# LayerNorms and gated residuals worked inside their PSUM banks, epsilon as a summed column, and another order of GpSimd's work

## The chip, the cores and the metric

One core of a Trainium2 chip (trn2) runs the whole program in one launch. The metric is the device time of an execution in microseconds, the median of the runs shown. The profile is of one execution more, taken by the hardware profiler. TensorE does the matrix products, VectorE and ScalarE work on tiles in SBUF (128 partitions) and on the eight PSUM banks (128 partitions x 512 fp32 numbers each) into which TensorE writes, GpSimd does elementwise work beside them, and SyncE's queue loads the weights.

## The reference, cut to what matters

All in fp32; x is 256 tokens of 1024. Two post-norm layers come first (i = 0 with differential attention, i = 1 with dilated attention over three window patterns), six LayerNorms in all, then a second block of two pre-norm layers with gates from a condition vector:

```python
def layer_norm(x, g, b):
    mu = jnp.mean(x, -1, keepdims=True)
    var = jnp.mean(jnp.square(x - mu), -1, keepdims=True)
    return (x - mu) * lax.rsqrt(var + LN_EPS) * g + b

# first block, for i in range(2)
h = mixer_i(x)
x = layer_norm(ALPHA * x + h, ln_g[i, 0], ln_b[i, 0])
x = layer_norm(ALPHA * x + memory_cross_attention(x, mem, ...), ln_g[i, 1], ln_b[i, 1])
x = layer_norm(ALPHA * x + conv_glu(x, ...), ln_g[i, 2], ln_b[i, 2])

# second block, for i in range(2); modulate(h, sh, s) = h * (1 + s) + sh
def rmsnorm(x, g):
    return x * lax.rsqrt(jnp.mean(x * x, axis=-1, keepdims=True) + EPS) * g
sh1, s1, g1, sh2, s2, g2 = split(silu(c) @ ada_w[i] + ada_b[i], 6)
y = (ssd_mixer, conformer_conv_module)[i](modulate(rmsnorm(x, norm_mix_g[i]), sh1, s1))
x = x + g1 * y
x = x + g2 * swiglu(modulate(rmsnorm(x, norm_ffn_g[i]), sh2, s2), ffn_w_in[i], ffn_w_out[i])
# at the end: rmsnorm(x, final_norm_g)
```

## The kernel before, in words

**Weights and precision.** The weights come as slabs of 128 x 2048 numbers, in the order in which they are used, into a ring of four (`ring`, loaded by SyncE's queue). A product of fp32 numbers is done as three products of the faster fp32r type: ScalarE copies a slab's high part in two halves (`w_hi`, L2807), GpSimd subtracts it from the slab in two halves of 1024 columns (`w_lo`, function `lo(stage, slab)`, L2218), and TensorE sums w_hi x_hi, w_lo x_hi and w_hi x_lo in a bank (L1710 to L1714, or L1742 to L1745 where tokens are rows of the result; 48 matmuls of 128x256 a slab). The inputs x are split likewise, into x_hi and x_lo. A product whose weights need no such care reads the ring directly (`rows`, L1815).

**Who depends on whom.** Each engine works through its own program strictly in order; between them stand semaphores, counted by a bookkeeping class. `free["dve"][b]` says that VectorE has done with bank b, `full["dve"][b]` that TensorE has filled it, `x_ready` that a half of a LayerNorm's tile is done, `res_ready` that a half of a residual is added, `x_split` that a piece of x is split, `var_ready` and `rstd_ready` pass a variance to GpSimd and its root back. Banks 0 to 3 hold a product of 256 tokens x 1024: tile tt (128 tokens) and half h in bank 2 tt + h.

**A LayerNorm** on VectorE (`norm_rows`, two tiles): for each half L2344 computes ALPHA x + bank into x (SBUF) and so frees the bank, and `bn_stats` reads it; `bn_aggr` gives mean and variance; L2350 adds epsilon, one `tensor_scalar` over two elements. GpSimd raises that to the power -1/2 (`rstd()`, L2197). Meanwhile L2361 (`centre`) subtracts the mean and multiplies by the gain row; L2372 (`norm_scale`) multiplies by the root and adds the bias row. TensorE then transposes the tiles (`tokens_to_T`, L1853), which releases the splits (L2484). GpSimd loads the next LayerNorm's two rows once x is done (`ln_rows`, L2204). The LayerNorms come at about 157, 251, 493, 799, 892 and 1125 us. The sixth is followed at once by the second block, and ScalarE takes the squares of its rows.

**A gated residual** on VectorE (`residual`, four times, in front of the stages h0, pw1 and h1 and at the end): the gate row is spread over partitions by TensorE (L1269) and copied out; for each bank, bank x gate goes to `dist` in SBUF (L575 with the token's root of the scan's norm; L565 and L568 with a bias row first; L581 plain), L589 adds it to x. ScalarE sums the squares of each half (`row_squares`, L1181), L509 adds two halves and epsilon in one `scalar_tensor_tensor`, GpSimd takes the root, L519 scales the rows, TensorE transposes them (L1284), ScalarE puts gain and shift to them, VectorE splits them (L526, L527). The gain columns come from `gains` (L547, 128x16, both inputs in SBUF); at h0 this product stands between the norm of the scan's output and the first bank of the residual.

**The order of GpSimd's work** is written out by hand: a loop over k = 0 to 4 for the first five LayerNorms (L2261 on; two roots, the row DMA, then the remainders of the following stages; before the roots come the remainders that the next stage needs first), and for the second block a list of stages in `more_pool` (h0, ho0, pw1, h1, ho1: remainders of slabs 0 and 1, two roots, the rest). GpSimd's instructions before and after each other are therefore waits as well: a root stands behind the remainder listed ahead of it. `turn_late(1)` (L2563) is a pair of 32x32 transposes of a late part of the modulation, on VectorE between the fifth LayerNorm and the splits behind it.

Of the kernel before, what the change touches and what calls it, by code (L numbers as in the profile page):

```python
# [26 lines left out]
ALU = mybir.AluOpType  # L27
# [3 lines left out]
P = 128  # L31
# [80 lines left out]
for _name, _n in [("lambda", 256), ("subln", 128), ("dt_bias", 64), ("a_log", 64), ("d_skip", 32)]:  # L112
# [8 lines left out]
             "y_hi", "o_hi", "var_o", "rstd_o", "x_hi", "res_ready", "ada_kept", "hh_ready",  # L121
# [58 lines left out]
def build(nc, slabs, x_in, xT_in, memT_in, ctx_in, pt_in, row_in, ln_in, wdt_in, out):  # L180
    with ExitStack() as ctx:
# [55 lines left out]
        st_mv = small[:, 24:28].rearrange("p (t c) -> p t c", t=2)  # L237
# [132 lines left out]
        sq4 = small[:, 206:210]  # L370
# [40 lines left out]
        def more_pool(pool, L, rstd, ln_rows, lo, los):  # L411
# [63 lines left out]
            lo("h0", 1)  # L475
            rstd()
            rstd()
            los("h0", 2, 1)
# [3 lines left out]
            lo("pw1", 1)  # L482
            rstd()
            rstd()
            for j in range(2, KC):
                lo("pw1", j)
# [3 lines left out]
            lo("h1", 1)  # L490
# [3 lines left out]
            rstd()  # L494
# [10 lines left out]
        def more_vector(v, L, step, network, split_x, by_chunks, norm_stats, norm_scale):  # L505
            def row_var(tt):

                v.wait_ge(S["sq_ready"], L.took("sq_ready", 2))
                v.scalar_tensor_tensor(out=st_var, in0=sq4[:, 2 * tt:2 * tt + 1].to_broadcast([P, 2]),  # L509
                                       scalar=EPS, in1=sq4[:, 2 * tt + 1:2 * tt + 2].to_broadcast([P, 2]),  # L510
                                       op0=ALU.add, op1=ALU.add).then_inc(S["var_ready"], 1)
                v.wait_ge(S["var_ready"], L.own("var_ready"))
# [38 lines left out]
            def residual(n, stage=None, bias=False, by_row=None):  # L551
# [6 lines left out]
                def gate_times(b):  # L558
# [4 lines left out]
                    t = dist[:, h, :]  # L563
                    if bias:
                        v.tensor_tensor(t, bank[b][:, :], bias_row[:, c], ALU.add) \  # L565
                            .then_inc(free["dve"][b], 1)
                        v.wait_ge(free["dve"][b], L.freed(b))
# [6 lines left out]
                    elif by_row is not None:  # L574
                        v.scalar_tensor_tensor(out=t, in0=bank[b][:, :],  # L575
                                               scalar=by_row[:, b // 2:b // 2 + 1],
                                               in1=gate_row[:, c], op0=ALU.mult, op1=ALU.mult) \
                            .then_inc(free["dve"][b], 1)
                        v.wait_ge(free["dve"][b], L.freed(b))
                    else:  # L580
                        v.tensor_tensor(t, bank[b][:, :], gate_row[:, c], ALU.mult) \  # L581
                            .then_inc(free["dve"][b], 1)
                        v.wait_ge(free["dve"][b], L.freed(b))

                def added(b):
# [3 lines left out]
                    v.tensor_tensor(x[:, tt, c], x[:, tt, c], dist[:, h, :], ALU.add) \  # L589
# [2524 lines left out]
```

## Time and profile before

| | |
|---|---|
| runs | 2073.53, 2075.59, 2081.66 us; median 2075.59 |
| profiled execution | span 2073.7 us, 34083 instructions; its own time isn't listed apart from the span |
| PE (TensorE matmul) | 1929.1 us busy, 93% of the span |
| PEld (TensorE weight load) | 1704.5 us, 82% |
| DVE (VectorE) | 1045.7 us, 50% |
| ACT (ScalarE) | 999.0 us, 48% |
| POOL (GpSimd) | 1254.0 us, 60%; of these 1084.5 us are remainders (L2218, 448 of them) |
| DMA | 342.30 MB, mean 165 GB/s |

The busy times of engines overlap, so they don't add up to the span. An engine's idle time costs only what the chain to the end has to wait for. In the timeline a row gives start and length in microseconds, the engine, the line, the tiles, and in brackets how long the engine had stood idle and what ended that. PEclk is the clock that TensorE was granted, as a share of full speed. The span is cut into 40 slices of 51.8 us in the page's second part.

### The profile page before, as it was taken

To read this page: it belongs to the slowest core of one execution; us is meant where nothing else is said; L and a number is where in the kernel's file an instruction comes from. 1 tells how busy PE (TensorE), PEld (TensorE's weight loads), DVE (VectorE), ACT (ScalarE), POOL (GpSimd) and SP (SyncE) were. 2 spreads that over 40 slices of the span, in tenths; PEclk is the share of its full clock that TensorE was granted. 3 is DMA by queue.
4 is the path that set the end of the run, shared out by engine and by line. 5 is a ranking of instruction groups with operands and counts; after the bars stand their busy time and mean duration, and the time that the engine had idled before them with its cause. 6 is when DMAs were issued, how large, how long until landed. Compare 5 with 4: busy or idle time off the path is not lost.

```text
span 2073.7 us, 34083 instructions
## 1 busy us (share of the span) xinstructions
PE 1929.1 (93%) x13629; PEld 1704.5 (82%) x13629; DVE 1045.7 (50%) x1524; ACT 999.0 (48%) x1726; POOL 1254.0 (60%) x583
## 2 busy tenths in 40 slices
PE   7999999998999989989999899898879999998997
PEld 7889788987999866868988788876669987958996
DVE  4473336633610173146666655688665533855631
ACT  4554344543444473435543444378745545525542
POOL 8767466687888504546788334200468886327895
PEclk9999999999999999999999899999989999989999
DMA  6335368764555404357763122221234554324552
GB/s 259 141 141 185 113 248 309 306 262 162 184 192 191 145 1 174 151 203 305 310 260 144 64 79 102 81 82 62 82 132 182 182 186 149 113 82 153 193 188 104
DMA packets 49217, 342.30 MB, mean 165 GB/s; under 512 B 5264, under 2 KB 7312, under 8 KB 8144
## 3 DMA queue, kind: packets, MB, share of 16 engines
q1 hardware_dynamic: 47440, 331.02, 43.5%
q0 software_dynamic: 1664, 9.70, 1.2%
q8 instruction: 80, 1.31, 0.3%
q14 instruction: 33, 0.27, 0.0%
HBM read 339.65 MB, written 1.05 MB: 164 GB/s over the span
## 4 chain that ended last, share of the span: by engine, by line
PE 72%; DVE 14%; ACT 6%; POOL 4%; issue 2%; DMA 2%; DVEq 0%; SPq 0%; ACTq 0%; POOLq 0%
PE bank L1710 13%; PE bank L1714 12%; PE bank L1712 12%; PE bank L1765 12%; POOL w_lo L2218 2%; PE bank L1940 2%; PE bank L1815 2%; PE bank L1312 2%; PE bank L1314 2%; PE bank L1315 2%; PE bank L1745 2%; PE bank L1744 2%; PE bank L1742 2%; ACT arena L1146 2%; DMA ring<-slabs_dram 2%
## 5 line engine op out<-in xcount | busy, mean ns | idle before, releaser
L2218 POOL TENSOR_TENSOR w_lo<-ring,w_hi 128x1024 fp32r<-128x1024 f32 x360 | 875.6, 2458 | 294.6 <-ACT w_hi L2807 294.3
L1710 PE MATMUL bank<-x_hi,w_hi 128*128 128x256 f32 x2176 | 616.6, 283 | 19.0 <-POOL w_lo L2218 14.7
L1714 PE MATMUL bank<-x_lo,w_hi 128*128 128x256 f32 x2176 | 618.0, 284 | 0.0
L2807 ACT ACTIVATE w_hi<-ring 128x1024 fp32r<-128x1024 f32 x448 | 448.8, 1052 | 334.3 <-DMA ring<-slabs_dram 326.9
L1710 PEld LDWEIGHTS bank<-x_hi,w_hi 128*128 128x128 f32 x2176 | 414.0, 190 | 38.8 <-issue 36.9
L1714 PEld LDWEIGHTS bank<-x_lo,w_hi 128*128 128x128 f32 x2176 | 413.1, 190 | 0.0
L1712 PE MATMUL bank<-x_hi,w_lo 128*128 128x256 f32 x1472 | 412.3, 280 | 0.0
L1712 PEld LDWEIGHTS bank<-x_hi,w_lo 128*128 128x128 f32 x1472 | 280.5, 191 | 0.0
L2218 POOL TENSOR_TENSOR w_hi<-ring,w_hi 128x1024 fp32r<-128x1024 f32 x88 | 208.9, 2397 | 105.0 <-ACT w_hi L2807 105.0
L2731 ACT ACTIVATE arena<-bank 128x512 f32<-128x512 f32 (+1 forms) x178 | 98.0, 563 | 284.4 <-PE bank L1714 191.3
L1712 PE MATMUL bank<-x_hi,w_hi 128*128 128x256 f32 x704 | 197.8, 281 | 0.0
L416 POOL TENSOR_TENSOR w_lo<-ring,w_half 128x1024 fp32r<-128x1024 f32 x32 | 77.1, 2417 | 112.3 <-ACT w_half L1033 112.2
L1712 PEld LDWEIGHTS bank<-x_hi,w_hi 128*128 128x128 f32 x704 | 133.5, 190 | 0.0
L729 DVE SCALAR_TENSOR_TENSOR arena<-bank,pt,arena 128x508 f32<-128x508 f32 (+3 forms) x128 | 87.2, 682 | 60.0 <-ACT arena L1048 56.4
L1765 PE MATMUL bank<-w_hi,h_hi 128*128 128x512 f32 x352 | 111.8, 394 | 3.8 <-POOL w_lo L2218 1.6
L1765 PE MATMUL bank<-w_lo,h_hi 128*128 128x512 f32 x352 | 111.3, 394 | 0.0
L1765 PE MATMUL bank<-w_hi,h_lo 128*128 128x512 f32 x352 | 111.0, 393 | 0.0
L2438 DVE TENSOR_TENSOR h_lo<-arena,h_hi 128x256 f32 (+1 forms) x44 | 90.5, 2057 | 33.3 <-ACT h_hi L2889 33.3
L1312 PE MATMUL bank<-s_hi,w_half 128*128 128x512 f32 (+1 forms) x288 | 104.6, 363 | 2.0 <-DVE s_lo L661 1.9
L2415 DVE TENSOR_TENSOR h_lo<-arena,h_hi 128x256 f32 (+1 forms) x44 | 101.5, 2308 | 5.0
L1314 PE MATMUL bank<-s_lo,w_half 128*128 128x512 f32 (+1 forms) x288 | 101.8, 353 | 0.0
L1315 PE MATMUL bank<-s_hi,w_lo 128*128 128x512 f32 (+1 forms) x288 | 101.8, 353 | 0.0
(350 smaller groups left out, 3538.5 us busy)
## 6 DMA issues: line engine op xcount, KB each, us to landing
ring<-slabs_dram SPq DMA_DIRECT2D x308, 1024.0 KB, 4.8
lnrow<-ln_dram POOLq DMA_DIRECT2D x6, 1024.0 KB, 5.4
arena<-slabs_dram SPq DMA_DIRECT2D x4, 1024.0 KB, 8.2
xt<-xT_dram SPq DMA_DIRECT2D x1, 1024.0 KB, 5.7
xt<-memT_dram SPq DMA_DIRECT2D x1, 1024.0 KB, 11.8
x<-x_dram SPq DMA_DIRECT2D x1, 1024.0 KB, 13.6
arena<-ctx_dram POOLq DMA_DIRECT2D x1, 1024.0 KB, 6.0
lnrow<-ln_dram POOLq DMA_DIRECT2D x2, 512.0 KB, 4.8
```

Source lines behind the costliest of these rows:

```text
L1312: ins = pe.matmul(dst, wh[:, k, :], hi_(k), start=(k == 0), stop=False)
L1314: pe.matmul(dst, wh[:, k, :], lo_(k), start=False, stop=False)
L1315: ins = pe.matmul(dst, wl[:, k, :], hi_(k), start=False, stop=(k == KC - 1))
L1710: ins = pe.matmul(dst, wh[:, k, c], src[0][:, k, :], start=(k == 0), stop=False)
L1712: ins = pe.matmul(dst, wl[:, k, c], src[0][:, k, :], start=False, stop=False)
L1714: ins = pe.matmul(dst, wh[:, k, c], src[1][:, k, :], start=False, stop=(k == KC - 1))
L1765: ins = pe.matmul(bank[2 * tt + h][:, :], st, w[:, k, h * 512:(h + 1) * 512], start=(first and n == 0), stop=(end and n == 2))
L2218: pool.tensor_tensor(dst[:, c], ring[:, s, c], w_hi[:, s, c].bitcast(F32), ALU.subtract).then_inc(S["lo_ready"], 1)
L2415: v.tensor_tensor(h_lo[:, j, :], act[:, u, :], h_hi[:, j, :].bitcast(F32), ALU.subtract).then_inc(S["hT_ready"], 1)
L2438: v.tensor_tensor(h_lo[:, j, :], act[:, u, :], h_hi[:, j, :].bitcast(F32), ALU.subtract).then_inc(S["hT_ready"], 1)
L2731: a.activation(dst, bank[b][:, :] if src is None else src, ACT.Copy if not kw else ACT.Identity, **kw).then_inc(free["act"][b], 1)
L2807: a.activation(w_hi[:, g % RING, c], ring[:, g % RING, c], ACT.Copy) \
```

## The change

What it does:

1. The first five LayerNorms keep ALPHA x + bank in the bank, centre it there, and only the last op writes x and frees the bank. The sixth works on x in SBUF as before. TensorE's transposes and the next row DMA wait for `free["dve"]` in place of `x_ready`.
2. The residuals' gate products are written back to their bank; the addition to x frees it. `res_ready` is gone, and ScalarE's squares wait for the freed bank.
3. Epsilon stands in a column beside the variance (or the two sums of squares), put there by two memsets at the start; a `tensor_reduce` over that row takes the place of L2350 and L509.
4. `gains(0, 4, "nf0")` moves from in front of the first residual to in front of the scan's second part; `turn_late(1)` moves behind the splits that follow the fifth LayerNorm.
5. On GpSimd, one remainder each for k = 0, 1, 2 and 3 now stands right behind the two roots and ahead of the row DMA (for k = 2 it stood ahead of the roots, for the others behind the DMA). In h0, pw1 and h1 slab 1's remainder moves behind the roots and a wait until all of x is split.

```diff
 def norm_stats(tt, rows):
+    in_bank = rows < 5
     for h in range(2):
+        b = 2 * tt + h
         part = x[:, tt, h * 512:(h + 1) * 512]
-        v.scalar_tensor_tensor(out=part, in0=part, scalar=ALPHA,
-                               in1=bank[2 * tt + h][:, :], op0=ALU.mult,
-                               op1=ALU.add).then_inc(free["dve"][2 * tt + h], 1)
-        v.wait_ge(free["dve"][2 * tt + h], L.freed(2 * tt + h))
+        if in_bank:
+            step(v.scalar_tensor_tensor(out=bank[b][:, :], in0=part, scalar=ALPHA,
+                                        in1=bank[b][:, :], op0=ALU.mult, op1=ALU.add))
+            part = bank[b][:, :]
...
-    v.tensor_scalar(st_var, st_mv[:, tt, 1:2].to_broadcast([P, 2]), LN_EPS,
-                    None, ALU.add).then_inc(S["var_ready"], 1)
+    v.tensor_reduce(st_var, st_mv[:, tt, 1:3].unsqueeze(1).to_broadcast([P, 2, 2]),
+                    AX.X, ALU.add).then_inc(S["var_ready"], 1)
...
 centre:
+    t = bank[2 * tt + h][:, :] if in_bank else x[:, tt, c]
+    step(v.scalar_tensor_tensor(out=t, in0=t, scalar=st_mv[:, tt, 0:1],
+                                in1=lnrow[:, 0, c], op0=ALU.subtract, op1=ALU.mult))
 norm_scale:
+    ins = v.scalar_tensor_tensor(out=x[:, tt, c],
+                                 in0=bank[b][:, :] if in_bank else x[:, tt, c],
+                                 scalar=st_rstd[:, 0:1], in1=lnrow[:, 1, c],
+                                 op0=ALU.mult, op1=ALU.add)
+    if in_bank:
+        ins.then_inc(free["dve"][b], 1)
...
 residual:
-    t = dist[:, h, :]
+    t = bank[b][:, :]
-    v.tensor_tensor(t, bank[b][:, :], gate_row[:, c], ALU.mult) \
-        .then_inc(free["dve"][b], 1)
-    v.wait_ge(free["dve"][b], L.freed(b))
+    step(v.tensor_tensor(t, t, gate_row[:, c], ALU.mult))
...
-    v.tensor_tensor(x[:, tt, c], x[:, tt, c], dist[:, h, :], ALU.add) \
-        .then_inc(S["res_ready"], 1)
+    v.tensor_tensor(x[:, tt, c], x[:, tt, c], bank[b][:, :], ALU.add) \
+        .then_inc(free["dve"][b], 1)
...
 more_pool:
             lo("h0", 0)
-            lo("h0", 1)
             rstd()
             rstd()
+            pool.wait_ge(S["x_split"], marks["split0"])
+            lo("h0", 1)
...
 the loop over k:
                 if k == 2:
                     lo("gq0", 0)
-                    lo("gq0", 1)
...
                 rstd()
                 rstd()
+                if k in (0, 3):
+                    lo(f"xv{k // 3}", 2)
+                if k == 1:
+                    lo("xk1", 2)
+                if k == 2:
+                    lo("gq0", 1)
                 ln_rows(k + 1)
```

The lines of TensorE, ScalarE and SyncE come in the same sequence as before. GpSimd around the third and the fourth LayerNorm (k = 2 and 3; `lnrow` are the LayerNorm's rows, a remainder is two rows of w_lo), before:

```order
L2218 TENSOR_TENSOR w_lo_49<-ring,w_hi_50 128x1024 [waits hi_ready] x26
L2197 TENSOR_TENSOR small<-small 128x2 [waits var_ready] x2
L2204 DMA lnrow<-ln_dram 128x2048 [waits x_ready]
L2218 TENSOR_TENSOR w_lo_49<-ring,w_hi_50 128x1024 [waits hi_ready] x72
L2197 TENSOR_TENSOR small<-small 128x2 [waits var_ready] x2
```

and now:

```order
L2219 TENSOR_TENSOR w_lo_49<-ring,w_hi_50 128x1024 [waits hi_ready] x24
L2198 TENSOR_TENSOR small<-small 128x2 [waits var_ready] x2
L2219 TENSOR_TENSOR w_lo_49<-ring,w_hi_50 128x1024 [waits hi_ready] x2
L2205 DMA lnrow<-ln_dram 128x2048 [waits free_dve3]
L2219 TENSOR_TENSOR w_lo_49<-ring,w_hi_50 128x1024 [waits hi_ready] x72
L2198 TENSOR_TENSOR small<-small 128x2 [waits var_ready] x2
L2219 TENSOR_TENSOR w_lo_49<-ring,w_hi_50 128x1024 [waits hi_ready] x2
```

Two halves of a remainder have passed the third LayerNorm's roots; at the fourth, two have passed the row DMA. GpSimd at the first residual (h0), before:

```order
L425 TENSOR_TENSOR w_lo_49<-ring,w_swo16384_72 128x1024 [waits hi_ready] x2
L2218 TENSOR_TENSOR w_lo_49<-ring,w_hi_50 128x1024 [waits hi_ready] x4
L2197 TENSOR_TENSOR small<-small 128x2 [waits var_ready] x2
L155 UNCONDITIONAL_BRANCH
L155 ISA
```

and now:

```order
L425 TENSOR_TENSOR w_lo_49<-ring,w_swo16384_72 128x1024 [waits hi_ready] x2
L2219 TENSOR_TENSOR w_lo_49<-ring,w_hi_50 128x1024 [waits hi_ready] x2
L2198 TENSOR_TENSOR small<-small 128x2 [waits var_ready] x2
L2219 TENSOR_TENSOR w_lo_49<-ring,w_hi_50 128x1024 [waits hi_ready,x_split]
L2219 TENSOR_TENSOR w_lo_49<-ring,w_hi_50 128x1024 [waits hi_ready]
```

Slab 1's two halves of h0 stand behind the roots and wait for the splits. VectorE at the first residual, before:

```order
L617 TENSOR_SCALAR small<-small 128x2 [waits free_dve6]
L547 SCALAR_TENSOR_TENSOR small<-mod,pt 128x16 [waits rstd_ready,var_ready]
L575 SCALAR_TENSOR_TENSOR dist<-bank,small,lnrow 128x512 [waits free_act2,free_act3,free_act1,full_dve0,free_act0,mod_ready]
L589 TENSOR_TENSOR x<-x,dist 128x512 [waits free_dve0]
L575 SCALAR_TENSOR_TENSOR dist<-bank,small,lnrow 128x512 [waits full_dve1,res_ready]
```

and now:

```order
L611 TENSOR_SCALAR small<-small 128x2 [waits free_dve6]
L574 SCALAR_TENSOR_TENSOR bank<-bank,small,lnrow 128x512 [waits free_act2,free_act1,free_act3,free_act0,full_dve0,rstd_ready,var_ready]
L583 TENSOR_TENSOR x<-x,bank 128x512 [waits v_step]
L574 SCALAR_TENSOR_TENSOR bank<-bank,small,lnrow 128x512 [waits full_dve1,free_dve0]
L583 TENSOR_TENSOR x<-x,bank 128x512 [waits v_step]
```

The gain product (L547 before, L548 now) has left this place; it now stands 170 rows earlier, ahead of the wait for `conv_done`.

## Rows read from the trace of the kernel before

**Rows 1.** The page: GpSimd's 40 slices, and the chain's shares by engine.

```profile
POOL 8767466687888504546788334200468886327895
...
PE 72%; DVE 14%; ACT 6%; POOL 4%; issue 2%; DMA 2%; DVEq 0%; SPq 0%; ACTq 0%; POOLq 0%
```

**Rows 2.** Waits of TensorE: us in total, times, longest.

```profile
PE bank L1284 <- DVE arena L519: 15.4, 6, 4.0
PE bank L1853 <- DVE x L2372: 11.4, 8, 3.3
```

**Rows 3.** Single lines: duration ns min/median/max, first to last start, forms.

```profile
L2344 DVE SCALAR_TENSOR_TENSOR x<-x,bank x24: 686/687/689, 156.8 to 1135.5; 128x512 f32<-128x512 f32 x24
...
L2350 DVE TENSOR_SCALAR small<-small x12: 169/169/2403, 160.0 to 1137.2; 128x2 f32<-128x2 f32 x12
...
L2361 DVE SCALAR_TENSOR_TENSOR x<-x,small,lnrow x24: 750/766/2842, 160.2 to 1139.2; 128x512 f32<-128x512 f32 x24
```

**Rows 4.** Timeline behind the first LayerNorm.

```profile
169.37 0.70 POOL L2197 TENSOR_TENSOR small<-small 128x2 f32<-128x2 f32 x1 [5.87 <-DVE small L2350]
...
173.44 11.77 POOL L2218 TENSOR_TENSOR w_lo<-ring,w_hi 128x1024 fp32r<-128x1024 f32 x5
...
178.19 0.38 PE L1742 MATMUL bank<-w_hi,m_hi 128*128 128x256 f32 x1 [2.65 <-POOL w_lo L2218]
```

**Rows 5.** Timeline behind the second LayerNorm.

```profile
270.97 0.35 PE L1710 MATMUL bank<-m_hi,w_hi 128*128 128x256 f32 x1 [1.82 <-POOL w_lo L2218]
```

**Rows 6.** Timeline of the third LayerNorm.

```profile
494.73 4.77 POOL L2218 TENSOR_TENSOR w_lo<-ring,w_hi 128x1024 fp32r<-128x1024 f32 x2 [1.29 <-ACT w_hi L2807]
...
496.48 0.70 DVE L2350 TENSOR_SCALAR small<-small 128x2 f32<-128x2 f32 x1
...
500.75 0.75 DVE L2372 SCALAR_TENSOR_TENSOR x<-x,small,lnrow 128x512 f32<-128x512 f32 x1 [0.69 <-POOL small L2197]
```

**Rows 7.** Timeline behind the fifth LayerNorm.

```profile
907.88 0.93 DVE L2563 STREAM_TRANSPOSE xt<-xt 128x256 f32<-128x256 f32 x2
...
911.33 1.94 PE L1940 MATMUL bank<-ring,sc_in 128*32 128x256 f32 x16 [2.32 <-DVE x_lo L2484]
```

**Rows 8.** Timeline of the first residual (h0).

```profile
1516.33 19.28 DVE L547 SCALAR_TENSOR_TENSOR small<-mod,pt 128x16 f32<-128x16 f32 x1 [0.89 <-POOL small L2195]
...
1536.45 1.16 PE L1269 MATMUL bank<-ident,mod 128*128 128x128 f32 x8 [1.60 <-DVE dist L575]
...
1541.62 1.97 PE L1284 MATMUL bank<-ident,arena 128*128 128x128 f32 x8 [4.01 <-DVE arena L519]
```

**Rows 9.** Timeline of the second residual (pw1).

```profile
1735.30 0.69 DVE L581 TENSOR_TENSOR dist<-bank,lnrow 128x512 f32<-128x512 f32 x1
...
1737.53 1.19 POOL L2197 TENSOR_TENSOR small<-small 128x2 f32<-128x2 f32 x1
```

**Rows 10.** Timeline of the third residual (h1).

```profile
1859.17 4.88 PE L1815 MATMUL bank<-ring,arena 128*128 128x512 f32 x11
...
1864.16 0.69 DVE L565 TENSOR_TENSOR dist<-bank,lnrow 128x512 f32<-128x512 f32 x1
...
1865.85 1.19 POOL L2197 TENSOR_TENSOR small<-small 128x2 f32<-128x2 f32 x1 [3.00 <-DVE small L509]
```

**Rows 11.** Timeline of the last residual.

```profile
2061.75 1.20 POOL L2197 TENSOR_TENSOR small<-small 128x2 f32<-128x2 f32 x1 [10.90 <-DVE small L509]
```

**Rows 12.** Five windows: us, busy (instructions) by engine, PEclk, DMA share, GB/s.

```profile
500.00:530.00 30.00, 23.89 (x183) 21.57 (x183) 12.14 (x20) 10.92 (x18) 15.51 (x9) 0.83 0.40 149
905.00:935.00 30.00, 25.44 (x212) 21.82 (x216) 14.10 (x22) 11.65 (x18) 14.78 (x8) 0.83 0.63 236
1535.00:1570.00 35.00, 26.42 (x185) 25.65 (x186) 18.32 (x33) 18.09 (x38) 16.73 (x9) 0.80 0.29 108
1735.00:1765.00 30.00, 25.00 (x182) 23.86 (x181) 12.74 (x25) 19.94 (x43) 15.62 (x8) 0.89 0.40 141
1860.00:1895.00 35.00, 27.90 (x191) 24.86 (x190) 20.12 (x34) 17.75 (x37) 19.14 (x11) 0.90 0.39 136
```

More of the change, by code:

```diff
@@ L369, in build @@
         pair_sum = part("pair_sum", arena_at + 4 * 28480, 64)
-        sq4 = small[:, 206:210]
+        sq_eps = small[:, 216:222].rearrange("p (t c) -> p t c", t=2)
         uraw = cut(0, 8, 512)
@@ L481, in more_pool @@
             lo("pw1", 0)
-            lo("pw1", 1)
             rstd()
             rstd()
-            for j in range(2, KC):
+            pool.wait_ge(S["x_split"], marks["split1"])
+            for j in range(1, KC):
                 lo("pw1", j)
@@ L489, in more_pool @@
             lo("h1", 0)
-            lo("h1", 1)
+            rstd()
             rstd()
@@ L562, in gate_times @@
                     v.wait_ge(full["dve"][b], L.filled(b))
-                    t = dist[:, h, :]
+                    t = bank[b][:, :]
                     if bias:
-                        v.tensor_tensor(t, bank[b][:, :], bias_row[:, c], ALU.add) \
-                            .then_inc(free["dve"][b], 1)
-                        v.wait_ge(free["dve"][b], L.freed(b))
+                        step(v.tensor_tensor(t, t, bias_row[:, c], ALU.add))
                         ins = v.tensor_tensor(t, t, gate_row[:, c], ALU.mult)
@@ L574, in gate_times @@
                     elif by_row is not None:
[L575 to L579, printed above, removed]
-                    else:
-                        v.tensor_tensor(t, bank[b][:, :], gate_row[:, c], ALU.mult) \
-                            .then_inc(free["dve"][b], 1)
-                        v.wait_ge(free["dve"][b], L.freed(b))
+                        step(v.scalar_tensor_tensor(out=t, in0=t, scalar=by_row[:, b // 2:b // 2 + 1],
+                                                    in1=gate_row[:, c], op0=ALU.mult, op1=ALU.mult))
+                    else:
+                        step(v.tensor_tensor(t, t, gate_row[:, c], ALU.mult))
                 def added(b):
@@ L781, in more_vector @@
                 states(g)
+            gains(0, 4, "nf0")
             v.wait_ge(S["conv_done"], L.took("conv_done"))
@@ L1288, in rms_to_T, with split_tiles @@
                 marks["x" + stage] = mark("act")
-            def split_tiles():
-                return {2 * q: [(S["x_split"], L.took("x_split", 1 if q else 3))] for q in range(4)}
+            def split_tiles(n):
+                waits = {2 * q: [(S["x_split"], L.took("x_split", 1 if q else 3))] for q in range(4)}
+                marks[f"split{n}"] = L.now(("took", "x_split"))
+                return waits
             def network(stage):
@@ L1839, in tokens_to_T @@
             def tokens_to_T(used_up=False, by_class=False, between=None):
+                marks.setdefault("normed", []).append(L.now(("dve", 3)))
                 for tt in range(NT):
@@ L2202, in ln_rows @@
                 if k:
-                    pool.wait_ge(S["x_ready"], L.took("x_ready", 2 * NT))
+                    pool.wait_ge(free["dve"][3], marks["normed"][k - 1])
                 pool.dma_start(lnrow[:, :, :], ln_in[:, 2 * k:2 * k + 2, :].to_broadcast([P, 2, D])
@@ L2339, in norm_stats @@
             def norm_stats(tt, rows):
+                in_bank = rows < 5
                 for h in range(2):
+                    b = 2 * tt + h
                     part = x[:, tt, h * 512:(h + 1) * 512]
[L2343 to L2351 removed]
+                    v.wait_ge(full["dve"][b], L.filled(b))
+                    if in_bank:
+                        step(v.scalar_tensor_tensor(out=bank[b][:, :], in0=part, scalar=ALPHA,
+                                                    in1=bank[b][:, :], op0=ALU.mult, op1=ALU.add))
+                        part = bank[b][:, :]
+                    else:
+                        v.scalar_tensor_tensor(out=part, in0=part, scalar=ALPHA, in1=bank[b][:, :],
+                                               op0=ALU.mult, op1=ALU.add).then_inc(free["dve"][b], 1)
+                        v.wait_ge(free["dve"][b], L.freed(b))
+                    step(v.bn_stats(st_bn[:, tt, h, :], part))
+                step(v.bn_aggr(st_mv[:, tt, 0:2], st_bn[:, tt, :, :]))
+                if tt == 0 and rows == 0:
+                    v.wait_ge(S["consts"], 1)
+                v.tensor_reduce(st_var, st_mv[:, tt, 1:3].unsqueeze(1).to_broadcast([P, 2, 2]),
+                                AX.X, ALU.add).then_inc(S["var_ready"], 1)
                 v.wait_ge(S["var_ready"], L.own("var_ready"))
```

62 lines of the change are left out of this document (30 added, 32 removed).

## The prediction

> **What bounds the kernel now.** I read the chain of waits first. It runs mostly through TensorE's matmuls and spends 14% of the span on VectorE, 6% on ScalarE and 4% on GpSimd [rows 1]: TensorE is the bound, and only time in which it stands still, or runs at its lower clock, can be won. The waits of TensorE come second: 15.4 us for the scaled rows of the residuals (L519) in front of the transposes L1284, and 11.4 us for the last op of the LayerNorms (L2372) in front of the transposes L1853 [rows 2]. Third come the lines themselves. The reader should see two behaviours. The add L2344, which reads x and a bank, always takes 0.69 us; the centring L2361, same width but both inputs in SBUF, takes 0.75 to 2.84, and the two-element L2350 takes 0.17 to 2.40 [rows 3]. So a VectorE op with a second SBUF input, or the small tensor_scalar, waits while GpSimd works at a remainder, and an op with one input in a bank does not. Last, timelines of each norm and residual, and the granted clock around five of them.
>
> **The sum.** The base is the profiled execution, whose span of 2073.7 us is all the time known of it; the median of the runs is 1.9 above. Gains are taken at TensorE's next step.
>
> *First LayerNorm.* TensorE is busy with the memory's projection while VectorE norms, so shorter norm ops gain nothing. But the remainder of slab 2 of that projection starts at 173.44, after the row DMA, though GpSimd's second root ended at 170.07 (169.37 + 0.70), and TensorE waits 2.65 us for it [rows 4]. It now follows the root, 3.4 us earlier: 2.6 gained. The row DMA goes out behind it, up to 5 us later, for rows that the next LayerNorm uses some 90 us on: nothing.
>
> *Second.* Same pattern, 1.8 [rows 5]. *Fourth:* norm and remainder hidden by matmuls, 0.
>
> *Third.* GpSimd works on the remainder of slab 1 until 499.50 (494.73 + 4.77), and only then takes the root; the op that scales starts at 500.75 [rows 6]. The variance op began at 496.48 and was itself held to 0.70 us. Now slab 1 comes behind the roots: 496.48 + 0.17 (the free variance op, rows 3) + 0.07 + 0.70 (a free root, rows 4) + 0.10 = 497.5. The second tile's ops follow in line and keep the 3.2. The remainder put off starts about 504 and is done about 509, while TensorE takes slab 0 from about 508 and wants slab 1 about 514.
>
> *Fifth.* A remainder keeps GpSimd busy in front of the root before and after, so the norm gains nothing. But two 32x32 transposes (0.93 us, line L2563) stood ahead of the splits for whose bank TensorE waits 2.32 us [rows 7]; they go behind them: 0.9. The copy that needs them comes about 2 us later, and with it a remainder that TensorE wants only 10 us on. The *sixth* keeps its ops in SBUF: 0.
>
> *First residual (h0).* The gain product L547, 128x16 from two SBUF inputs, took 19.28 us from 1516.33, behind remainders without a pause [rows 8]; the residual began only then, and TensorE waited 1.60 us for its bank and 4.01 for the scaled rows. Moved ahead of the scan, the product meets a GpSimd whose slices there read 2, 0, 0 [rows 1]. Its price there is 0.2 to 19.3, and I take 0.2, in idle time. Banks 0 and 1 are full some 5 us before the matmuls end, so their four ops hide; from bank 2 (estimated 1.4 us before TensorE's matmuls end at 1534.85, the gate broadcast's 1536.45 less its wait of 1.60) it is 0.75 + 0.2 + 0.8 (root) + 0.6 (half the rows scaled): the rows are there at about 1535.8, before the 1.16 us gate broadcast ends at 1536.0. Both waits go, 5.6, plus 0.2 where the second root no longer shares with an add: 5.8.
>
> *Second residual (pw1).* The third bank's product began at 1735.30 when the bank was full; then 0.69 + 0.2 + 0.07 puts the root at 1736.25 instead of 1737.53, and at 0.70 instead of 1.19 us [rows 9]: 1.8. *Third (h1):* eleven matmuls in 4.88 us from 1859.17 end at 1864.05, the last two in bank 3, so bank 2 was full at about 1863.1, and VectorE came at 1864.16; 1.0 for that and 0.5 for the root (1.19 to 0.70): 1.5 [rows 10]. *Last:* the root's 1.20 becomes 0.70: 0.5 [rows 11].
>
> The added waits: in three places GpSimd holds slab 1's remainder until all splits of x are done, and behind it queue the rest of the net's remainders, for which TensorE waits. TensorE's first matmul starts when six split ops of 256 columns are left; at half of the 0.75 us of a 512-wide op [rows 3] the last ends 2.2 us later by my estimate. A remainder takes 4.8 [rows 6], and TensorE wants its second half after slab 0's 48 matmuls and a dozen of slab 1's, at 25.44/212 = 0.12 us each [rows 12] 7.2: 7.0 against 7.2. I take 0; the bounds are a gain of nothing and a loss of 0.9 each. The two memsets at the start lie where GpSimd waits for the first slab; the changed semaphores release nothing later than TensorE asks for it.
>
> What no row shows is a VectorE op that *writes* a bank, or reads and writes the same one. Below, nothing suggests under 0.69 us; above, the nearest step between free ops of 512 is 0.06 (0.69 to 0.75, rows 3). I take 0 extra, since the reading side costs nothing. The small reduce has the same kind of bounds, 0.17 to 2.40; where it counts GpSimd is idle, so 0.17 either way.
> The Trainium skill ("VectorE: DVE Perf Modes", the section on the TRN2 errata) charges an op with a PSUM source 62 cycles more than one from SBUF, which is 0.065 us at 0.96 GHz; it speaks against working in the banks, and the sum would be 2.0 us worse by it. The rows disagree as far as they go, 0.69 for the bank reader.
>
> Sum of the waits: 2.6 + 1.8 + 3.2 + 0.9 + 5.8 + 1.8 + 1.5 + 0.5 = 18.1.
>
> *Clock.* In the five stretches around the third and fifth norm and the three residuals the mean granted clock is 0.83, 0.83, 0.80, 0.89 and 0.90 [rows 12]; the level falls from 2.4 to 1.2 GHz behind TensorE's waits. That is 30 x 0.17 twice, 35 x 0.20, 30 x 0.11 and 35 x 0.10, in all 22 to 24 us of matmul time lost. Of the 26.8 us of waiting in [rows 2] the terms above take 12.3 (3.2, 5.8, 1.8, 1.5); in proportion 10 to 11 would come back; but the level drops whole, and transposes in between keep it low, so I take 6, bounds 0 and 24.
>
> Total 24.1: span 2049.6, median **2051.5 us**.
>
> **Rivals.** *Bank ops a little dearer.* If each bank op costs 0.065 more, about 11 exposed at the third norm, 11 at the fifth and 8 in the residuals make 2.0: 2053.5. For: more ops touch a bank. Against: L2344. The rule above is this case. *The waits return.* TensorE, come earlier, finds the next slab not landed or not split; then the 4.4 us of the first two norms go and the clock gives nothing: 2075.6 - 13.7 = 2061.9. For: ScalarE's copies mostly wait for landings. Against: all listed remainders end well before use. *The clock comes back.* 18 of the 24 us: 2075.6 - 36 = 2039.5. For: after the first two norms the clock stays at its upper level. Against: every residual keeps a wait of over 2 us. *In-place ops take a second pass.* Reading and writing one bank costs the 0.69 us of the op again [rows 3]; some 40 such ops are exposed then, the residuals' hidden ones among them, so +27.6: 2079.1, no change. *Slower.* The same mechanism at two more passes (a bank write that stalls the read): +55, 2106.7; it decides from 0.6 us extra per op, where the 24 are eaten, and shows over 0.5% from 0.9. Against both: a write to SBUF costs no pass either. That the edit does not do what it says (products that still wait, since GpSimd is the one blocked) falls under the returning waits.
>
> **How the numbers follow.** Forecast 0.62, dearer bank ops 0.11, returning waits 0.13, clock back 0.08, second pass 0.04, slower 0.02. A measurement of this kernel tells about 0.5% (10.4 us) from no change; below 2065.2 lie the first four but for 0.03 of their edge: faster 0.91, same 0.07, slower 0.02. The range takes the forecast with its clock bound, the dearer ops, the returning waits and most of the clock's case: 2041 to 2063.
>
> **What would show it.** The centring (L2361 before) and the gate products (L575 before) at 0.69 to 0.76 us whatever GpSimd does; the roots at 0.70; the gain product at 0.2; TensorE's waits at 178 and 271 gone; its wait before the first L1284 group gone, the other shorter; the mean clock at h0 above 0.85. It is wrong if bank ops read over 0.8 us, if TensorE waits for remainders early in h0, pw1 or h1, or if the five stretches lose as much clock as before.

## The result, and the profile after

The changed kernel takes 2055.3 us (median of 4 runs, 2053.58 to 2055.88), the kernel before 2077.2 (4 runs); the ratio is 0.989, with a 95% interval of 0.9873 to 0.9907. The forecast was 2051.5 with a range of 2041 to 2063: faster, as forecast, and inside the range. The profiled executions have spans of 2053.7 and 2073.7 us, 20.0 apart; the forecast's own sum was 24.1.

The page after: GpSimd's slices, much as before, and the chain by engine, which answers to [rows 1]: VectorE's share was 14%, GpSimd's 4% and TensorE's 72%.

```profile
POOL 8768467686888405456778344300369886417995
...
PE 77%; DVE 11%; ACT 6%; POOL 3%; issue 2%; DMA 1%; DVEq 0%; SPq 0%; ACTq 0%; POOLq 0%
```

TensorE's waits (us in total, times, longest) that answer to [rows 2]. The scaled rows of the residuals fell from 15.4 to 9.9, the LayerNorms' last op from 11.4 to 9.5:

```profile
PE bank L1279 <- DVE arena L520: 9.9, 5, 3.4
PE bank L1852 <- DVE x L2385: 9.5, 6, 3.3
```

Single lines after (ns min/median/max), answering to [rows 3]: the add, the centring in a bank, the same line for the sixth norm in SBUF, the last op reading a bank, the summed epsilon, a gate product, and the gain product:

```profile
L2351 DVE SCALAR_TENSOR_TENSOR bank<-x,bank x20: 695/695/697, 157.0 to 893.9; 128x512 f32<-128x512 f32 x20
...
L2374 DVE SCALAR_TENSOR_TENSOR bank<-bank,small,lnrow x20: 757/759/760, 160.4 to 897.5; 128x512 f32<-128x512 f32 x20
L2374 DVE SCALAR_TENSOR_TENSOR x<-x,small,lnrow x4: 750/766/2700, 1117.8 to 1128.7; 128x512 f32<-128x512 f32 x4
...
L2385 DVE SCALAR_TENSOR_TENSOR x<-bank,small,lnrow x20: 749/750/753, 163.3 to 898.2; 128x512 f32<-128x512 f32 x20
...
L2362 DVE TENSOR_REDUCE small<-small x12: 156/157/158, 160.2 to 1126.7; 128x2 f32<-128x4 f32 x12
...
L577 DVE TENSOR_TENSOR bank<-bank,lnrow x8: 699/699/700, 1715.8 to 2044.4; 128x512 f32<-128x512 f32 x8
...
L548 DVE SCALAR_TENSOR_TENSOR small<-mod,pt x4: 174/177/2270, 1067.3 to 1821.3; 128x16 f32<-128x16 f32 x4
```

The reader should compare the maxima. In a bank the centring never takes over 0.760 us, whatever GpSimd does; in SBUF the same line still takes up to 2.70. Writing a bank instead of SBUF costs 8 ns (695 against 687 for the add).

Timelines after, of the places of [rows 4 to 8], in order of time. First norm: second root, then the remainder. Second and third norm, and the residual in h0:

```profile
169.10 0.69 POOL L2198 TENSOR_TENSOR small<-small 128x2 f32<-128x2 f32 x1 [5.89 <-DVE small L2362]
169.75 4.81 POOL L2219 TENSOR_TENSOR w_lo<-ring,w_hi 128x1024 fp32r<-128x1024 f32 x2
...
175.50 0.36 PE L1740 MATMUL bank<-w_hi,m_hi 128*128 128x256 f32 x1
...
264.91 0.36 PE L1708 MATMUL bank<-m_hi,w_hi 128*128 128x256 f32 x1
...
489.05 0.71 POOL L2198 TENSOR_TENSOR small<-small 128x2 f32<-128x2 f32 x1 [3.36 <-DVE small L2362]
...
489.88 0.75 DVE L2385 SCALAR_TENSOR_TENSOR x<-bank,small,lnrow 128x512 f32<-128x512 f32 x1
...
497.26 0.66 PE L1852 MATMUL bank<-ident,x 128*128 128x128 f32 x4 [2.92 <-DVE x L2385]
...
1525.63 1.05 PE L1263 MATMUL bank<-ident,mod 128*128 128x128 f32 x8
...
1526.91 1.18 PE L1279 MATMUL bank<-ident,arena 128*128 128x128 f32 x8 [0.23 <-DVE arena L520]
...
1531.80 1.18 PE L1279 MATMUL bank<-ident,arena 128*128 128x128 f32 x8 [2.82 <-DVE arena L520]
```

The products that had waited 2.65 and 1.82 us for a remainder [rows 4, 5] start without a wait. The third norm scales at 489.88; its first bank was taken up 7.69 us earlier than before (485.64 against 493.33), the scaling 10.87 earlier (500.75 in [rows 6]), so 3.2 were won in between. At h0 the waits of 1.60 and 4.01 [rows 8] are 0 and 0.23. But the wait for the second tile's rows, 1.70 before, is 2.82.

The five stretches after, moved along with TensorE's lead, which the table below gives (columns as in [rows 12]); the granted clock there was 0.83, 0.83, 0.80, 0.89 and 0.90:

```profile
490.00:520.00 30.00, 25.47 (x201) 22.97 (x200) 11.96 (x19) 10.50 (x17) 19.12 (x10) 0.89 0.46 174
895.00:925.00 30.00, 25.25 (x217) 21.22 (x218) 15.25 (x25) 11.99 (x18) 15.51 (x8) 0.89 0.66 250
1524.30:1559.30 35.00, 30.54 (x231) 29.48 (x230) 24.66 (x29) 18.74 (x36) 24.26 (x12) 0.90 0.41 150
1718.00:1748.00 30.00, 26.05 (x184) 24.44 (x184) 13.15 (x25) 19.95 (x44) 16.59 (x9) 0.89 0.41 141
1840.00:1875.00 35.00, 29.60 (x192) 25.39 (x191) 23.97 (x33) 17.52 (x37) 19.07 (x10) 0.90 0.37 136
```

TensorE runs the same 13629 matmuls in the same order, so its lead over the kernel before can be read at every one of them (start before less start after, us):

| place | lead ahead of it | lead behind it | gained | forecast |
|---|---|---|---|---|
| first norm | 0 | 2.7 | 2.7 | 2.6 |
| between first and second norm, near 226 us | 2.7 | 4.0 | 1.3 | 0 |
| second norm | 4.0 | 7.7 | 3.7 | 1.8 |
| third norm | 7.7 | 10.9 | 3.1 | 3.2 |
| fifth norm | 8.8 | 10.3 | 1.5 | 0.9 |
| h0 | 9.1 | 15.2 | 6.1 | 5.8 |
| pw1 | 15.2 | 16.6 | 1.4 | 1.8 |
| h1 | 17.7 | 19.5 | 1.9 | 1.5 |
| last residual | 19.5 | 20.0 | 0.5 | 0.5 |
| elsewhere, between the places | | | -2.2 | 0 |
| clock, apart | | | in the rows above | 6 |

The lead is rounded, and it still moves by a few tenths in the first microseconds behind a place. Between the places it also differs by chance: the run below with only the gain product put back has a lead of 10.0 us behind the third norm and 11.6 in front of h0, the changed kernel 10.9 and 9.1, though the two do the same work up to there but for one op of 0.17 us.

### The profile page after: what moved, and what is told of

Its sections match the earlier page's. It is cut to its first block, busy times and chain, and to the rows that moved or that the text cites. A ratio compares the mean times of both kernels' runs of the same rounds, so it can differ in the third digit from the quotient of the medians.

```text
span 2053.7 us, 34088 instructions
## 1 busy us (share of the span) xinstructions
PE 1920.8 (94%) x13629; PEld 1700.4 (83%) x13629; DVE 1109.8 (54%) x1524; ACT 998.6 (49%) x1726; POOL 1252.0 (61%) x585
## 3 DMA queue, kind: packets, MB, share of 16 engines
HBM read 339.65 MB, written 1.05 MB: 166 GB/s over the span
## 4 chain that ended last, share of the span: by engine, by line
PE 77%; DVE 11%; ACT 6%; POOL 3%; issue 2%; DMA 1%; DVEq 0%; SPq 0%; ACTq 0%; POOLq 0%
PE bank L1708 13%; PE bank L1712 13%; PE bank L1763 13%; PE bank L1710 12%; PE bank L1813 3%; PE bank L1743 2%; PE bank L1742 2%; PE bank L1740 2%; PE bank L1939 2%; PE bank L1309 2%; PE bank L1311 2%; PE bank L1312 2%; ACT arena L1140 2%; DVE arena L723 2%; PE bank L1531 1%
## 5 line engine op out<-in xcount | busy, mean ns | idle before, releaser
L1710 PE MATMUL bank<-x_hi,w_lo 128*128 128x256 f32 x1472 | 414.3, 281 | 0.0
L1710 PEld LDWEIGHTS bank<-x_hi,w_lo 128*128 128x128 f32 x1472 | 282.4, 192 | 0.0
L1710 PE MATMUL bank<-x_hi,w_hi 128*128 128x256 f32 x704 | 197.5, 281 | 0.0
L1710 PEld LDWEIGHTS bank<-x_hi,w_hi 128*128 128x128 f32 x704 | 133.3, 189 | 0.0
L2432 DVE TENSOR_TENSOR arena<-arena 128x256 f32<-128x256 f32 x44 | 96.9, 2202 | 23.8 <-ACT arena L2899 14.5
L2457 DVE TENSOR_TENSOR h_lo<-arena,h_hi 128x256 f32 (+1 forms) x44 | 90.6, 2059 | 33.3 <-ACT h_hi L2909 33.3
L2711 DVE CUSTOM_DVE_ANT_0 arena<-bank,dist 128x512 f32<-128x512 f32 x32 | 22.1, 692 | 148.9 <-PE bank L2116 148.3
```

Source lines behind the costliest of these rows:

```text
L1710: ins = pe.matmul(dst, wl[:, k, c], src[0][:, k, :], start=False, stop=False)
L2432: step(v.tensor_tensor(act[:, u, :], act[:, u, :], val, ALU.mult))
L2457: v.tensor_tensor(h_lo[:, j, :], act[:, u, :], h_hi[:, j, :].bitcast(F32), ALU.subtract).then_inc(S["hT_ready"], 1)
```

## The experiments

Each time stands beside that of the kernel before, measured on the same chip at the same time. Where there is a single run the reading rests on its trace.

**GpSimd's old order, the rest as changed.** Every remainder back where it was:

```diff
             lo("h0", 0)
+            lo("h0", 1)
             rstd()
             rstd()
-            pool.wait_ge(S["x_split"], marks["split0"])
-            lo("h0", 1)
...
```

> The changed kernel with GpSimd's order of before in all places; the work in the banks, the summed epsilon, the moved gain product and turn_late stay. Theory (two parts that each give some, and overlap at h0): nothing at the first three norms, 1.5 us at the fifth, about 5 at h0 (the root at most 0.6 late behind slab 1's remainder), 1.5 each at pw1 and h1, 0.5 at the end: about 10 us off the kernel before, near 2066. Rival, the order alone is what gains: as before, 2076. Rival, the banks alone are what gains: 2056 to 2059.

Measured: 2064.64 us against 2075.83, ratio 0.9949 (0.9936 to 0.9962). About half of the gain is left. TensorE's lead stays between -1.8 and 1.6 us until the fifth norm (0.8 is the middle value), and is 6.2 behind h0 and 10.3 behind h1. So the three first norms need the order, and the residuals give most of theirs without it.

**The new order alone, the rest as before.**

```diff
                 rstd()
                 rstd()
+                if k in (0, 3):
+                    lo(f"xv{k // 3}", 2)
...
                 ln_rows(k + 1)
```

> The kernel before with nothing but the new order of GpSimd's work (and its three waits for the splits). Theory: the waits at 178 and 271 go with the clock behind them (about 8 us by the trace of after); at the third norm the first tile comes 3.2 earlier but the second tile's two-input SBUF ops are then held by the remainder behind the roots, 0 to 2 us worse than before in the sum; h0 4.5 (the product L547 is released after slab 0's remainder), pw1 and h1 1.5 each: 14 us, near 2062. Rival, the order alone is what gains: 2055 to 2057, and L2361 stays under 0.8 us at the third norm. Rival, the banks alone: 2070 or more.

Measured: 2067.38 us against 2075.83, ratio 0.9965 (0.9952 to 0.9977). The rival "the order alone" falls, and the theory was 5 us too hopeful: it had let the first two norms gain. VectorE and GpSimd at the first norm of this kernel:

```profile
170.55 0.78 DVE L2368 SCALAR_TENSOR_TENSOR x<-x,small,lnrow 128x512 f32<-128x512 f32 x1
171.40 2.81 DVE L2379 SCALAR_TENSOR_TENSOR x<-x,small,lnrow 128x512 f32<-128x512 f32 x1
174.25 2.74 DVE L2368 SCALAR_TENSOR_TENSOR x<-x,small,lnrow 128x512 f32<-128x512 f32 x1
177.03 0.75 DVE L2379 SCALAR_TENSOR_TENSOR x<-x,small,lnrow 128x512 f32<-128x512 f32 x1
```

```profile
171.25 5.20 POOL L2222 TENSOR_TENSOR w_lo<-ring,w_hi 128x1024 fp32r<-128x1024 f32 x2
...
177.84 0.66 PE L1857 MATMUL bank<-ident,x 128*128 128x128 f32 x4 [2.69 <-DVE x L2379]
```

The remainder moved ahead of the DMA now runs beside the second tile's norm and holds two of its four SBUF ops for one half of a slab each, 2.8 and 2.7 us. TensorE no longer waits for the remainder but 2.69 us for the norm: the lead stays 0.1. The same happens at the second (1.97 us), and at the third, where 3.0 us are won on the first tile and lost on the second (lead -0.5). TensorE's wait in front of these transposes is 17.6 us in all, 11.4 before. At the norms neither edit is worth much alone: at the first product behind the third norm (L1710 before) the lead is -0.5 us with the order alone and 1.05 with the banks alone, and 8.9 to 10.9 in the seven kernels that have both at the three norms. At the residuals each alone gives most: in front of h0 the order alone has a lead of 0.2 us and at the end 8.2.

**The gain product back in front of the first residual.**

```diff
-            gains(0, 4, "nf0")
             v.wait_ge(S["conv_done"], L.took("conv_done"))
...
+            gains(0, 4, "nf0")
             residual(0, "h0", by_row=rstd2)
```

> The changed kernel with the gain product (128x16) put back in front of the first residual. Theory: it is held until GpSimd finishes slab 0's remainder, about 1.9 us past the moment bank 0 is full, and four bank ops later 0.5 us are left: TensorE comes 0.5 to 0.6 us later at the first scaled rows of h0, the rest as in the changed kernel. Rival, moving the product was the gain at h0: 4 to 5.6 us later there.

Measured: 2054.53 us (one run), the same as the changed kernel. The trace shows the small loss that was expected. The product is held for 14.60 us, until GpSimd is through with slab 0's remainder, and ends 1.8 us after bank 0 was full (judged by the changed kernel, where the residual starts 5.49 us ahead of the gate broadcast and not 3.71). TensorE then waits 0.69 us for the scaled rows instead of 0.23:

```profile
L548 DVE SCALAR_TENSOR_TENSOR small<-mod,pt x4: 174/176/14601, 1065.2 to 1819.5; 128x16 f32<-128x16 f32 x4
```

```profile
1504.72 14.60 DVE L548 SCALAR_TENSOR_TENSOR small<-mod,pt 128x16 f32<-128x16 f32 x1 [0.89 <-POOL small L2196]
1519.36 0.76 DVE L574 SCALAR_TENSOR_TENSOR bank<-bank,small,lnrow 128x512 f32<-128x512 f32 x1
...
1524.82 1.18 PE L1279 MATMUL bank<-ident,arena 128*128 128x128 f32 x8 [0.69 <-DVE arena L520]
```

**Both back: old order and product.** The two diffs above together.

> GpSimd's order of before AND the gain product in front of the first residual, the bank work and the rest as changed. Each of the two alone cost h0 nothing or little. Theory (either one frees h0, since the product waits for the last remainder listed ahead): now the product is held to about 19 us again and the residual starts after it; the waits in front of L1269 and of the first scaled rows return, about 4 us later at h0 than in the run with the old order alone: 2068 to 2069. Rival, h0 was gained by the bank work: no difference, 2064 to 2065.

Measured: 2069.5 us, against 2064.64 with the old order alone; the spans are 2067.8 and 2062.9. The product's single line here:

```profile
L546 DVE SCALAR_TENSOR_TENSOR small<-mod,pt x4: 175/1227/19337, 1074.7 to 1834.2; 128x16 f32<-128x16 f32 x4
```

TensorE waits 2.40 us for the bank and 2.77 for the scaled rows; with the old order alone it was 0 and 1.32. So h0's gain has two causes, either of which is enough for most of it (with the bank work in place, TensorE's lead grows by 0.1 us there with neither, 5.0 with the product moved, 5.7 with the order changed and 6.1 with both): the product leaves the place behind slab 1's remainder, or slab 1's remainder leaves.

**Epsilon added as before.** Back to `tensor_scalar` in the norms and `scalar_tensor_tensor` in the residuals:

```diff
-                v.tensor_reduce(st_var, st_mv[:, tt, 1:3].unsqueeze(1).to_broadcast([P, 2, 2]),
-                                AX.X, ALU.add).then_inc(S["var_ready"], 1)
+                v.tensor_scalar(st_var, st_mv[:, tt, 1:2].to_broadcast([P, 2]), LN_EPS,
+                                None, ALU.add).then_inc(S["var_ready"], 1)
...
```

> The changed kernel with epsilon added as before (tensor_scalar of two elements, and the scalar_tensor_tensor of two elements in the residuals), the rest unchanged. Theory: where GpSimd works at that moment its root stands behind the same remainder, so the small op's wait costs nothing more: 0 to 1 us in all, with single small ops of up to 2.4 us. Rival, the summed column is worth its own: each such wait adds to the chain, 3 us or more at the third, fifth and sixth norm and in the residuals.

Measured: 2055.22 us (one run): nothing. The small op is held again, at the first, second, fourth and fifth norm, and it doesn't matter, since the root that needs it stands behind the same remainder:

```profile
L2363 DVE TENSOR_SCALAR small<-small x12: 169/170/2265, 160.2 to 1125.4; 128x2 f32<-128x2 f32 x12
```

**The first, then the second norm's remainder back behind the DMA.**

```diff
-                if k in (0, 3):
-                    lo(f"xv{k // 3}", 2)
+                if k == 3:
+                    lo("xv1", 2)
...
                 ln_rows(k + 1)
+                if k == 0:
+                    lo("xv0", 2)
```

> The changed kernel with only the remainder at the first norm (slab 2 of the memory's projection) put back behind the row DMA. Theory: TensorE's wait of 2.7 us near 178 returns, and with it the lower clock in the stretch of 20 us around the first self-attention transposes (0.91 before, 1.00 in the changed kernel): 2.9 + 1 us. Rival, the clock there has nothing to do with this wait: 2.9 us and the clock stays at 1.00 until the second norm.

> The changed kernel with only the remainder at the second norm put back behind the row DMA. Theory: the wait of 1.8 us before the products behind the second norm returns, and with it the lower clock behind it (0.91 over 20 us before): 1.8 + 1.6 us. Rival, the clock is independent: 1.8 us and the clock stays at 1.00.

Measured: 2056.61 and 2058.92 us (one run each). The first wait returns at 2.1 us, and TensorE's lead is 2.4 smaller there. The second returns only in part, as two waits of 0.35 and 0.59: the norm in the banks is done earlier, and with it the row DMA and the remainder behind that, which starts at 264.41 against 268.45 before, while TensorE's lead is 2.5. Of the 3.5 us that this kernel's span is longer than the changed one's, 1.5 lie at the second norm; the rest lies where the code is the same. The rows of TensorE in that kernel:

```profile
266.94 0.36 PE L1708 MATMUL bank<-m_hi,w_hi 128*128 128x256 f32 x1 [0.35 <-POOL w_lo L2219]
...
269.18 0.39 PE L1708 MATMUL bank<-m_hi,w_hi 128*128 128x256 f32 x1 [0.59 <-POOL w_lo L2219]
```

On the clock neither expectation is borne out. Around 220 us the granted clock is 0.91 with the first norm's remainder back, as expected, but it is 0.91 as well in kernels without that wait. Behind the second norm it is 1.00 where 0.91 was expected. Windows (columns as in [rows 12]) behind the second norm, of the kernel before, then of the one with the first norm's remainder back, then of the one with the second's:

```profile
260.00:280.00 20.00, 18.02 (x140) 17.51 (x140) 9.88 (x16) 7.73 (x12) 11.77 (x7) 0.91 0.47 169
```

```profile
257.00:277.00 20.00, 20.00 (x174) 20.00 (x173) 11.21 (x17) 7.59 (x11) 10.85 (x7) 1.00 0.61 233
```

```profile
256.00:276.00 20.00, 19.06 (x161) 18.64 (x160) 9.81 (x16) 9.40 (x13) 12.88 (x7) 1.00 0.60 210
```

The clock is 0.91 in the kernel before (a wait of 1.82 us) and with the order alone (1.97). It is 1.00 where there is no wait, where there are two of 0.35 and 0.59, with the old order and the banks (0.57 and 0.62), and with old order and product (1.13 and 0.60). So in these profiles, one of each kernel, the lower level at that place goes with the one long wait; shorter ones leave the upper level. In the stretch around 220 us it is 0.91 in all but two of the kernels, 1.00 in the changed one and in the next below, with the same work: of the 1.3 us that the changed profile wins there, 0.9 are chance (0.4 with the product put back).

**No waits for the splits.**

```diff
             rstd()
             rstd()
-            pool.wait_ge(S["x_split"], marks["split0"])
             lo("h0", 1)
...
```

> The changed kernel without GpSimd's three waits for the splits in h0, pw1 and h1: slab 1's remainder starts right behind the second root. Theory of the prediction (the wait costs TensorE nothing, a remainder started earlier holds the split ops, which read two SBUF tiles): the splits L527 and L528 grow to over 2 us and TensorE's first product of each net waits 2 to 6 us more, 6 to 15 us in all. Rival, the wait only delays: 0 to 3 us faster.

Measured: 2068.37 us (8 runs) against 2077.93, ratio 0.9959 (0.9947 to 0.9971): 13 us slower than the changed kernel, within the 6 to 15 expected, but at another op. VectorE and GpSimd at h0, then TensorE:

```profile
1529.34 0.93 POOL L2195 TENSOR_TENSOR small<-small 128x2 f32<-128x2 f32 x1 [3.85 <-DVE small L508]
1530.24 4.90 POOL L2216 TENSOR_TENSOR w_lo<-ring,w_hi 128x1024 fp32r<-128x1024 f32 x2
```

```profile
1530.49 4.94 DVE L517 TENSOR_SCALAR arena<-x,small 128x512 f32<-128x512 f32 x2
...
1532.99 1.12 PE L1276 MATMUL bank<-ident,arena 128*128 128x128 f32 x4 [4.78 <-DVE arena L517]
```

The remainder starts at 1530.24, the scaling of the second tile's rows (two ops, 1.01 us when free) at 1530.49, and the two together take 4.94. The splits come after the remainder and are not held. At pw1 it is the same, at h1 the wait before the transposes is 8.17 us. The op held here, `tensor_scalar`, has one SBUF tensor as input. The Trainium skill ("SBUF — State Buffer", section "Who interferes with whom") says that VectorE in a 2-port mode, which `copy`, `cast` and `tensor_scalar` can enter, or with two SBUF inputs, shares a port pair with GpSimd, and that the one that comes second is blocked until the first is done. The rows agree with the blocking: 0.5 us an op when free, 4.94 for two beside two halves of 2.45.

**One more remainder moved: the fifth norm.**

```diff
-                if k == 4:
-                    marks["lo_f1"] = L.now(("took", "hi_ready"))
-                    lo("f1", 1)
                 rstd()
                 rstd()
+                if k == 4:
+                    marks["lo_f1"] = L.now(("took", "hi_ready"))
+                    lo("f1", 1)
```

> The changed kernel with one more move: at the fifth norm slab 1's remainder (f1), which holds the root from 887.1 to 889.3, goes behind the two roots. Theory: the whole norm comes 2.2 us earlier, the ops in the banks are not held by the remainder now beside them, TensorE wants that slab only at 909: 2.2 us, up to 3.5 with the clock. Rival, the remainder then comes too late or holds the splits behind it: 0, or slower.

Measured: 2054.68 us against 2075.97, ratio 0.9897 (0.988 to 0.9913), which the times can't tell from the changed kernel. The profile has TensorE 1.7 us earlier at the end, where 2.2 were expected, and its wait before the norms' transposes down to 6.7 us.

**The sixth norm in its banks, its first root one remainder earlier.**

```diff
-            for c in range(4):
+            for c in range(3):
                 lo_half(c)
             rstd()
+            lo_half(3)
             rstd()
...
-                in_bank = rows < 5
+                in_bank = True
```

> The changed kernel with the sixth norm worked in its banks too, and its first root ahead of the last of the four remainders in front of it. Theory: the root starts at 1117.8 and not at 1119.9, the scaling 2.5 us earlier, TensorE's wait of 3.4 us near 1131 falls by 2.4: 2.4 us. Rival, the order of the roots alone decides and banks freed later stall TensorE's next products: 0 or slower.

Measured: 2051.26 us against 2075.97, ratio 0.9876 (0.9859 to 0.9892). GpSimd and VectorE there, and the transposes that had waited 3.39 us in the changed kernel:

```profile
1117.28 0.70 POOL L2200 TENSOR_TENSOR small<-small 128x2 f32<-128x2 f32 x1 [0.17 <-DVE small L2364]
1117.93 2.42 POOL L416 TENSOR_TENSOR w_lo<-ring,w_half 128x1024 fp32r<-128x1024 f32 x1
1118.09 0.75 DVE L2387 SCALAR_TENSOR_TENSOR x<-bank,small,lnrow 128x512 f32<-128x512 f32 x1
...
1128.09 1.06 PE L1339 MATMUL bank<-ident,arena 128*128 128x128 f32 x8 [0.90 <-DVE arena L618]
```

The scaling runs at its free 0.75 us beside a remainder, and the wait falls by 2.5 us as expected. TensorE is 3.9 us earlier at the end than in the changed kernel, more than the 2.4 expected; 0.9 of the rest is the eight transposes behind the wait, 1.06 us here and 1.94 there.

**Both of these together.** No further edit.

> Both of the last two together. Theory: the sum, 4.6 us, 2050 to 2051. Rival: no more than one of the two.

Measured: 2049.76 us against 2075.97, ratio 0.9873 (0.9857 to 0.989), the lowest median of all: 5.5 us under the changed kernel's and 1.5 under that of the sixth norm alone. The spans say 2046.7, 2049.8 and 2053.7. Its highest run (2050.63) is below the changed kernel's lowest (2053.58), which was measured at another time. Against the sixth norm alone the runs overlap (2049.23 to 2051.54 there, 2048.46 to 2050.63 here), so that the fifth norm's move adds anything is not shown.

## Why the prediction was right, and where its steps were not

**What bounds.** Right. What TensorE waited for went away. VectorE even became busier, 1109.8 us against 1045.7. In h0 and h1 it now stands behind GpSimd's remainders in two ops that were mostly free before, a product of two SBUF tiles (median 696 ns before, 2416 after) and a `cast` with one input (294 and 2271), and less in the subtraction behind them (mean 2308 and 1216); TensorE doesn't wait for them there. The cast, before and after:

```profile
L2414 DVE CAST h_hi<-arena x44: 293/294/295, 1559.7 to 2001.9; 128x256 f32 x40, 128x256 fp32r<-128x256 f32 x4
...
L2433 DVE CAST h_hi<-arena x44: 294/2271/2550, 1546.6 to 1990.9; 128x256 f32 x40, 128x256 fp32r<-128x256 f32 x4
```

**First and second norm.** The sizes of the waits (2.7 against 2.6; a wait of 1.8 gone, and 1.9 more from the clock) were right, the reason incomplete. "It now follows the root, 3.4 us earlier: 2.6 gained" left out that the remainder would then run beside the second tile's norm. The order alone shows it: 2.69 us of new wait. The first sentence of that step, "shorter norm ops gain nothing", is what failed; without the bank work the step is worth 0.

**Third norm.** Right to 0.1 us (3.1 against 3.2), and for the second tile again only because its ops are in the banks.

**Fifth norm.** 1.5 for 0.9: TensorE's wait for the splits fell from 2.32 to 1.35 as forecast, the rest is clock.

**h0, pw1, h1, end.** 6.1, 1.4, 1.9 and 0.5 against 5.8, 1.8, 1.5 and 0.5. The total holds; the cause given for h0 was one of two. Moving the product is worth about 0.5 us once the remainder has moved (the wait of 0.69 against 0.23), and 4.9 in the spans if it hasn't. At its new place it takes 0.17 us, at 1334.43, as taken.

**The added waits.** The step "I take 0; the bounds are a gain of nothing and a loss of 0.9 each" is right as the cost of the waits: in the changed kernel TensorE waits for no remainder in h0, pw1 or h1. It priced only their delay and never asked what they protect: 13 us over the three places.

**Bank ops and the small reduce.** 0 extra was taken, 8 ns measured; the last op, which reads a bank and writes SBUF, has 0.750 us against 0.752 from SBUF. The case of dearer bank ops (0.065 us an op), the second pass and the slower case are out. So is that of the returning waits: where a wait came back it was with the order alone. The summed epsilon is worth nothing here, as taken.

**Clock.** This is the term that was mis-sized: waits and clock together were to give 24.1, and the spans are 20.0 apart. Of the 24 us lost in the five stretches 7.1 came back (30 x 0.06 twice, 35 x 0.10), about the 6 taken. But lost matmul time is not elapsed time where a wait follows: at h0 the transposes and the gate broadcast between the two waits take 1.18 and 1.06 us instead of 1.97 and 1.90, and the wait behind them is 2.82 instead of 1.70, since ScalarE's and VectorE's chain to the second tile is nearly as long as it was: from the first tile's transposes to the second's it is 4.89 us, 5.36 before. The places gave 20.9 us where 18.1 were forecast for them without the clock, and 0.9 were lost between them: 1.9 net for the 6. Most of it came where no stretch had been drawn, behind the second norm (0.91 to 1.00), so that the total came out near is partly luck. The chance differences between the places are as large as this, so how much of the 6 the clock really gave stays open.

Two grounds given for this term don't hold. "After the first two norms the clock stays at its upper level" is true of the first only: behind the second it was 0.91 (260 to 280 us, above). And no row shows that the transposes "keep it low": at h0 before, the granted clock was back at 1.00 between two stretches of 0.50, with transposes on either side:

```profile
1538.50:1545.00 6.50, 3.38 (x16) 3.38 (x16) 4.16 (x8) 3.61 (x11) 1.23 (x1) 0.50 0.01 3
1545.20:1548.40 3.20, 1.26 (x9) 0.84 (x8) 2.99 (x7) 2.35 (x8) 0.93 (x1) 1.00 0.00 0
1548.80:1555.20 6.40, 5.62 (x26) 5.66 (x27) 2.75 (x8) 4.17 (x9) 3.10 (x2) 0.50 0.46 164
```

## What to carry to other kernels

A remainder or copy on GpSimd and a chain of SBUF ops on VectorE can't be overlapped by order alone: either the chain's ops read a bank, or the other work waits until they are through. Ask of each moved piece what it will run beside, and test edits that look independent apart and together; here two that were worth 1.05 us or less alone gave 9 to 11 us at the norms, and two others each did the same job. A term for the clock should be counted only where no wait follows that absorbs it.

## What the hardware showed unexpectedly

- Writing a PSUM bank from VectorE, in place, costs 8 ns over SBUF at 128x512 (695 against 687). Reading a bank in place of one of two SBUF inputs costs nothing (750 against 752).
- An SBUF-to-SBUF `tensor_scalar` with one input is held behind GpSimd's remainder as the two-input ops are (4.94 us for two ops of 0.5), and so is a `cast` (0.29 to 2.27 us).
- A wait of 1.8 to 2.0 us behind the second norm came with a granted clock of 0.91 over the next 20 us, waits of 0.35 to 1.13 with 1.00.
- What stays open: why the granted clock around 220 us differs between profiles of the same work, and what the bank work in the residuals and the move of `turn_late(1)` are worth each by itself; neither was run alone.
